# Norms, squares and first gates beside the neighbouring products, and a 64-token tile in two column groups

## The chip, the cores and the metric

The kernel runs on all eight cores of one Trainium2 chip. Each core computes 128 rows of the result, with all the rows of earlier tokens that these depend on; nothing is exchanged between cores. The time is device microseconds of the slowest core. TensorE is PE below, its weight loads PEld, VectorE DVE, ScalarE ACT, GpSimd POOL, and SyncE, which issues most transfers, SP.

## The reference, cut to what matters

Two layers over 512 tokens of width 1024. Everything is f32.

```python
def rms_norm(x, gain):
    return x * rsqrt(mean(x * x) + 1e-6) * gain
# layer 0: short convolution
b_gate, c_gate, u = split(rms_norm(x) @ w_in, 3)
x = x + (b_gate * conv3(c_gate * u)) @ w_out
# both layers: PEER, 8 heads, 16 of 16384 experts each
q = rms_norm(x) @ w_q; ... top 16 of pairs of key scores; gates = softmax
x = x + (gates * gelu(h @ u[experts].T)) @ v[experts]
# both layers: per-layer embedding
x = x + sigmoid(rms_norm(x) @ w_gate) * (p[i] @ w_proj)
# after layer 0: k, v = split(rms_norm(x) @ w_kv), k normed by head and rotated
# layer 1, ahead of PEER: dilated window attention, q from rms_norm(x) @ b_w_q, 24 heads
x = x + attention(q, k, v) @ w_o
```

## The kernel before, in words

**Tiles of tokens.** x lies with tokens on partitions, 128 to a tile. Layer 0 works on `SEEN`: two full tiles (near tokens) and a third in which only 64 rows are tokens (`KEYS = NEAR + FAR`, 320 in all); the convolution on four tiles (`CONV`, 450 columns); layer 1 on `OWN`, one tile. The router and the experts are computed over all 16384 experts, with gates that are zero where an expert was not picked.

**Products.** Weights come from HBM in chunks of 128 x 2048 f32 into five slots (`raw`). ACT rounds a chunk to a high part (`split_hi`, L242), DVE subtracts to get the low part (`split_lo`, L250), and PE makes three matmuls for one (`three`, L272 to L274: high by high, low by high, high by low). The left operand, the normed x turned so that its width lies on partitions, is in high and low slices too: eight slices of 128 (`h_hi`, `h_lo`). `product_turned` (L432) keeps the weights stationary and gives a turned result; `product_rows` (L472) keeps a tile of tokens stationary, streams 512 columns of weights, and takes two chunks (four slices each) for one bank of each tile; a chunk is done for every tile in turn, the 64-token one like a full one, and SP loads into a slot once the chunk five before it has been split. `ahead` (L260) sets the order on ACT and DVE: the split of chunk k+1 (k+2 with one tile), then what follows chunk k. The first chunk of the next product is split at the end of this one.

**Seams.** Each function opens blocks (`nc.Block()`), and at the end of one all engines meet. `norm` (L321) is a block of its own in front of each product: ACT squares each tile with a sum (L350), DVE and ACT make the inverse root (L352, L315 to L319), rows are scaled (L355, L371), PE transposes them (L387), and per slice ACT makes the high part (L361) and DVE the low (L377). `split_rows` (L397) does the same for the convolution's result, whose taps and gates DVE computes in `Conv.vector` (L1444) beside chunks 8 to 11 of the first product.

**Experts.** `expert_acts` (L764) multiplies by u, with the router beside it, and stores activations and gates to HBM. `expert_sum` (L1209) reads them back in sets of 8 x 128 experts (gates as `a_gate`), half a set h at a time: DVE gates (L1323), ACT and DVE split (L1298, L1330), and PE multiplies two chunks of v with each half. SP's first loads stand in `acts_and_gates_but_last` and `gates_last` (L865, L875), two chunks before the end of `expert_acts`. Of layer 0's sum, `add_turned` (L1381) brings the result back. `ple` (L1478) is the embedding: a product, the sigmoid, a small product, and x is added to.

## Time and profile before

| | us |
|---|---|
| median of three runs | 2117.43 |
| lowest, highest run | 2104.83, 2169.78 |
| the profiled execution, its own time | 2106.27 |
| its span on the slowest core (core 7) | 2104.5 |
| spans of the eight cores | 2083.7 to 2104.5 |

The profile is one execution, with the instructions of every engine over time. "Idle before" is the time an engine stood still ahead of an instruction, with what ended it; PEq and DVEq are the queues of these engines, where the meeting at a block's end shows. Matmul durations overlap: the distance between starts counts, not the duration. The times in the rows start with the span.

### The profile page before, as it was taken

The page shows a single profiled execution, that of the slowest core. Times are in us where ns is not written, and L with a number is a line of the kernel's source. Part 1 is how long each engine was busy: PE and PEld are TensorE (multiplying, and loading weights), DVE is VectorE, ACT ScalarE, POOL GpSimd, SP SyncE. Part 2 cuts the span into 40 slices and gives each one's busy share as a digit, 9 for nine tenths or more (in the row PEclk, how much of TensorE's full clock was granted, in tenths as well). Part 3 has the DMA queues.
Part 4 walks back from the last instruction along what each step waited for, and adds up shares of the span by engine and source line. Part 5 has one row for each costly group of instructions (what it writes and reads, how often), then busy time and mean ns, then how long its engine had stood idle before and what let it go on. Part 6 is the DMA issues. An engine that isn't in the chain of part 4 may idle for free. (4 is left out here: it accounts for less than half of the span.)

```text
span 2104.5 us, 27800 instructions; the slowest of 8 cores (2083.7 to 2104.5 us)
## 1 busy us (share of the span) xinstructions
PE 1920.2 (91%) x11056; PEld 1741.7 (83%) x11056; DVE 1346.2 (64%) x2314; ACT 1016.5 (48%) x1236; POOL 58.3 (3%) x51
## 2 busy tenths in 40 slices
PE   5977999999999995999999997797779999999997
PEld 4976999999999995999999996576567777777675
DVE  2273369989776653455545543546857778998886
ACT  4333353434777762333333333324455557867674
POOL 0000000001000000000000000000110101000000
PEclk9988999999999997999999998898878889999998
DMA  6222445555567679788887851143337888679994
GB/s 201 100 89 99 153 146 196 199 202 192 178 216 228 214 237 285 215 247 242 247 254 232 242 174 59 49 155 125 131 118 241 286 280 274 214 246 344 337 345 166
DMA packets 108032, 429.20 MB, mean 204 GB/s; under 512 B 8832, under 2 KB 64128, under 8 KB 65408
## 3 DMA queue, kind: packets, MB, share of 16 engines
q1 hardware_dynamic: 89056, 385.48, 56.9%
q10 hardware_dynamic: 18848, 41.95, 5.6%
q8 instruction: 88, 1.44, 0.3%
q14 instruction: 40, 0.33, 0.0%
HBM read 384.94 MB, written 42.47 MB: 203 GB/s over the span
## 5 line engine op out<-in xcount | busy, mean ns | idle before, releaser
L250 DVE TENSOR_TENSOR w_lo<-raw,w_hi 128x2048 fp32r<-128x2048 f32 x218 | 528.7, 2426 | 415.4 <-ACT w_hi L242 382.6
L242 ACT ACTIVATE w_hi<-raw 128x2048 fp32r<-128x2048 f32 x218 | 417.1, 1914 | 325.6 <-PE y L274 196.1
L274 PE MATMUL acc_pu<-h_hi_p,w_lo 128*128 128x320 f32 x1024 | 316.3, 309 | 0.0
L272 PE MATMUL y<-a_hi,w_hi 128*128 128x320 f32 x688 | 214.7, 312 | 23.3 <-DVE w_lo L250 15.1
L272 PE MATMUL acc_pu<-h_hi_p,w_hi 128*128 128x320 f32 x688 | 214.9, 312 | 1.3 <-PEq L608 1.2
L273 PE MATMUL y<-a_lo,w_hi 128*128 128x320 f32 x688 | 214.2, 311 | 0.0
L274 PE MATMUL y<-a_hi,w_lo 128*128 128x320 f32 x688 | 214.0, 311 | 0.0
L273 PE MATMUL acc_pu<-h_lo_p,w_hi 128*128 128x320 f32 x688 | 212.8, 309 | 0.0
L274 PEld LDWEIGHTS acc_pu<-h_hi_p,w_lo 128*128 128x128 f32 x1024 | 192.3, 188 | 0.0
L927 ACT ACTIVATE acts_ring<-acc_pu 128x320 f32<-128x320 f32 x128 | 56.1, 438 | 225.7 <-PE acc_pu L274 224.0
L272 PEld LDWEIGHTS y<-a_hi,w_hi 128*128 128x128 f32 x688 | 130.6, 190 | 23.8 <-DVE w_lo L250 15.3
L250 DVE TENSOR_TENSOR w_lo_v<-raw,w_hi_v 128x2048 fp32r<-128x2048 f32 x42 | 96.3, 2292 | 76.7 <-ACT w_hi_v L242 76.3
L242 ACT ACTIVATE w_hi_v<-raw 128x2048 fp32r<-128x2048 f32 x42 | 80.5, 1916 | 108.3 <-PE y L274 92.1
L272 PEld LDWEIGHTS acc_pu<-h_hi_p,w_hi 128*128 128x128 f32 x688 | 129.3, 188 | 1.7 <-issue 1.4
L273 PEld LDWEIGHTS y<-a_lo,w_hi 128*128 128x128 f32 x688 | 130.7, 190 | 0.0
L274 PEld LDWEIGHTS y<-a_hi,w_lo 128*128 128x128 f32 x688 | 130.6, 190 | 0.0
L273 PEld LDWEIGHTS acc_pu<-h_lo_p,w_hi 128*128 128x128 f32 x688 | 129.4, 188 | 0.0
L1074 DVE TENSOR_SCALAR hot<-iota,picks_turned 128x128 f32<-128x128 f32 x448 | 119.7, 341 | 0.0
L1175 PE MATMUL quad<-hot 128*128 128x128 f32 x896 | 110.0, 276 | 3.4 <-issue 2.6
L1175 PEld LDWEIGHTS quad<-hot 128*128 128x128 f32 x896 | 106.9, 191 | 7.0 <-issue 4.6
L272 PE MATMUL acc_pu<-h_hi_p,w_hi_pu 128*128 128x320 f32 x336 | 105.2, 313 | 0.0
L274 PE MATMUL y<-a_hi,w_lo_v 128*128 128x320 f32 x336 | 103.9, 309 | 0.0
(388 smaller groups left out, 4071.3 us busy)
## 6 DMA issues: line engine op xcount, KB each, us to landing
raw<-in_peer_u SPq DMA_DIRECT2D x128, 1024.0 KB, 7.3
raw<-in_peer_v SPq DMA_DIRECT2D x128, 1024.0 KB, 11.5
expert_acts<-acts_ring ACTq DMA_DIRECT2D x64, 320.0 KB, 4.3
expert_gates<-sub ACTq DMA_DIRECT2D x10, 2048.0 KB, 11.6
sub<-expert_acts SPq DMA_DIRECT2D x15, 1280.0 KB, 9.0
a_gate<-expert_gates SPq DMA_DIRECT2D x15, 1280.0 KB, 20.3
raw<-in_peer_wq SPq DMA_DIRECT2D x16, 1024.0 KB, 9.3
raw<-in_a_w_in SPq DMA_DIRECT2D x12, 1024.0 KB, 5.6
```

The source lines that it names most:

```text
L242: act.activation(self.hi(k), self.raw[:, c % RAW, :], ACT.Copy).then_inc(self.hi_ready, 1)
L250: eng.tensor_tensor(self.lo(k), self.raw[:, c % RAW, :], self.hi(k).bitcast(F32), ALU.subtract).then_inc(self.lo_of[c][0], 1)
L272: pe.matmul(out, lhi, rhi, start=first, stop=False)
L273: pe.matmul(out, lhi, rlo, start=False, stop=False)
L274: return pe.matmul(out, llo, rhi, start=False, stop=last)
L927: act.activation(ring[:, k % RING, b * W:(b + 1) * W], bank[n % 4][:, 0:W], ACT.Gelu).then_inc(out.sem, 1)
L1074: placed = dve.tensor_scalar(oh2[:, q % OHS, r, :], self.iota[:], turned[:, 1, t2:t2 + 1], turned[:, 2, t2:t2 + 1], ALU.is_equal, ALU.mult)
L1175: last = pe.matmul(token, oh1[:, q % OHS, r, :], oh2[:, q % OHS, r, :], start=True, stop=True)
```

## The change

- `norm` becomes `norm_parts`, whose parts run inside the product's block, in the product's own banks; PE waits for each slice (`ready`), not for the block. The high part of chunk 1 is made between the scaling and the slices on ACT, chunk 1's low part after them on DVE.
- The squares of all norms but the first are made by ACT at the end of the stage that last adds to x (`squares`), each after its tile's additions, and their sums are kept in `square_sums`.
- The convolution's taps run beside chunks 5 to 8, its gates and slices of the result beside 9 to 11, and the last two slices in the next product (`Last`).
- In `product_rows` with three tiles, the 64-token tile takes its high and low parts added up again (`h_far`) against the raw chunk, as plain f32 matmuls with 64 stationary columns; even slices write partitions 0 to 63 of the bank, odd ones 64 to 127, and DVE adds both halves. It is last in even chunks and first in odd ones. A slot of `raw` is then free when PE has done with the chunk.
- `expert_sum`: the first half set is gated at the end of `expert_acts` from gates still in SBUF where it can be, the activations of the second half are read before the stage ends, and the gating of h=2 and h=3 stands behind the splits of chunks 1 to 3.

PE, layer 0's embedding product (`acc_e`), from the transposes (`turn_e`, after: into `acc_e`'s banks) on. Before:

```order
L387 MATMUL turn_e<-ident,xn_e 128x128 x24
L341 UNCONDITIONAL_BRANCH
L525 UNCONDITIONAL_BRANCH
L272 MATMUL acc_e<-w_hi,h_hi_e 128x512
L273 MATMUL acc_e<-w_lo,h_hi_e 128x512
```

After, from the last matmuls of chunk 0's second tile to chunk 1:

```order
L282 MATMUL acc_e<-w_hi,h_lo_e 128x512
L280 MATMUL acc_e<-w_hi,h_hi_e 128x512
L281 MATMUL acc_e<-w_lo,h_hi_e 128x512
L282 MATMUL acc_e<-w_hi,h_lo_e 128x512
L616 MATMUL acc_e<-raw,h_far_e 64x512 x8
L280 MATMUL acc_e<-w_hi,h_hi_e 128x512
```

The two branches (end of the norm's block, start of the product's) are gone in the new order, and twelve matmuls a chunk for the third tile have become four; those of chunks 0 and 1 stand together.

DVE, the start of layer 0's expert sum (`sub`: activations and first gates, `a_lo`: low part of the gated activations, `w_lo`: of the weights). Before:

```order
L859 UNCONDITIONAL_BRANCH
L1310 UNCONDITIONAL_BRANCH
L1323 TENSOR_TENSOR sub<-sub 128x1280
L1330 TENSOR_TENSOR a_lo<-sub,a_hi 128x1280
L1323 TENSOR_TENSOR sub<-sub,a_gate 128x1280
L1330 TENSOR_TENSOR a_lo<-sub,a_hi 128x1280
L1323 TENSOR_TENSOR sub<-sub,a_gate 128x1280
L250 TENSOR_TENSOR w_lo<-raw,w_hi 128x2048
```

After:

```order
L872 TENSOR_TENSOR sub<-sub 128x4x288
L875 TENSOR_TENSOR sub<-sub 128x4x32
L973 UNCONDITIONAL_BRANCH
L1427 UNCONDITIONAL_BRANCH
L1443 TENSOR_TENSOR a_lo<-sub,a_hi 128x1280
L1436 TENSOR_TENSOR sub<-sub,a_gate 128x1280
L1443 TENSOR_TENSOR a_lo<-sub,a_hi 128x1280
L258 TENSOR_TENSOR w_lo<-raw,w_hi 128x2048
L258 TENSOR_TENSOR w_lo_v<-raw,w_hi_v 128x2048
L258 TENSOR_TENSOR w_lo<-raw,w_hi 128x2048
L1436 TENSOR_TENSOR sub<-sub,a_gate 128x1280 x2
```

The first gating moved in front of the block's end, and three weight splits in front of the gating of h=2.

The diff, cut:

```diff
+        if raw_read:
+            products, per = used
+            for k in range(total):
+                self.raw_free[self.chunks + k] = (products.sem, products.base + (k + 1) * per)
...
-            sp.wait_ge(*self.lo_of[c - RAW])
+            sp.wait_ge(*self.raw_free[c - RAW])
...
+        class Norm:
+            rows_made = made
+            def roots(act):
+                if made:
+                    return
+                for m, tile in enumerate(() if squared else tiles):
+                    if first:
+                        act.wait_ge(self.x_landed[tile].sem, 16)
+                    if m:
+                        act.wait_ge(sq.sem, sq.base + m)
+                    act.activation(junk[:], self.x(tile), ACT.Square, accum_out=ss[:, m:m + 1]).then_inc(sq.sem, 1)
+                act.wait_ge(root_in.sem, root_in.base + 1)
+                act.activation(t, v, ACT.Sqrt).then_inc(root.sem, 1)
+                act.wait_ge(inverse.sem, inverse.base + 1)
+                for m in range(1, n, 2):
+                    act.activation(xn[:, m, :], self.x(tiles[m]), ACT.Copy, scale=y[:, m:m + 1]).then_inc(scaled[1].sem, 1)
...
+            def highs(act):
+                if first:
+                    act.wait_ge(self.counter("gains_landed").sem, 16)
+                for k in range(DK):
+                    act.wait_ge(turned.sem, turned.base + k + 1)
+                    act.activation(h_hi[:, k, 0:room], bank[k][:, 0:room], ACT.Copy, scale=g[:, k:k + 1]).then_inc(hi_done.sem, 1)
...
+            def rows(dve):
+                if made:
+                    return
+                dve.wait_ge(sq.sem, sq.base + n)
+                dve.tensor_scalar(v, ss, 1.0 / D, EPS, ALU.mult, ALU.add).then_inc(root_in.sem, 1)
+                self.rsqrt_steps(dve, lambda: dve.wait_ge(root.sem, root.base + 1), v, y, t)
+                dve.sem_inc(inverse.sem, 1)
+                for m in range(0, n, 2):
+                    dve.tensor_scalar(xn[:, m, :], self.x(tiles[m]), y[:, m:m + 1], None, ALU.mult).then_inc(scaled[0].sem, 1)
...
+            def lows(dve):
+                if first:
+                    dve.wait_ge(self.counter("gains_landed").sem, 16)
+                for k in range(DK):
+                    dve.wait_ge(hi_done.sem, hi_done.base + k + 1)
+                    dve.scalar_tensor_tensor(h_lo[:, k, 0:room], bank[k][:, 0:room], g[:, k:k + 1], h_hi[:, k, 0:room].bitcast(F32),
+                                             ALU.mult, ALU.subtract).then_inc(lo_done.sem, 1)
...
+            def ready(eng, k):
+                eng.wait_ge(lo_done.sem, lo_done.base + k + 1)
...
+    def squares(self, act, span, junk, done, order=None):
+        sq = self.counter("norm_squares")
+        for n, m in enumerate(order or range(span.n)):
+            done(act, m)
+            if n:
+                act.wait_ge(sq.sem, sq.base + n)
+            act.activation(junk[:], self.x(span.tiles[m]), ACT.Square, accum_out=self.square_sums[:, m:m + 1]).then_inc(sq.sem, 1)
...
+                if norm and n == 0:
+                    norm.ready(pe, kk)
...
+                    if norm:
+                        norm.roots(act)
+                        if not self.led:
+                            self.split_hi(act, (done, 2), 0)
+                        self.split_hi(act, (done, 2), 1)
+                        norm.highs(act)
+                    self.ahead(total, lambda k: self.split_hi(act, (done, 2), k), evacuate, past=past)
...
+            order = lambda k: (far, *range(far)) if far and k % 2 else range(n)
...
+                    if norm:
+                        norm.roots(act)
+                        if norm.rows_made:
+                            norm.highs(act)
+                        self.split_hi(act, (done, n), 1)
+                        if not norm.rows_made:
+                            norm.highs(act)
+                    self.ahead(total, lambda k: self.split_hi(act, (done, n), k), follow, self.slots[0] - 1, past)
+                    if squares:
+                        self.squares(act, span, junk, lambda act, m: act.wait_ge(out.sem, out.base + total * n // 2 - n + place(1, m)), order(1))
...
+                            for m in order(k):
+                                dve.wait_ge(done.sem, done.base + n * k + place(k, m))
+                                of_m = bank[j % sets * n + m]
+                                if m == far:
+                                    finish(dve, j, m, of_m[0:FAR, :], slice(0, FAR), False).then_inc(far_first.sem, 1)
+                                    dve.wait_ge(far_first.sem, far_first.base + j + 1)
+                                    finish(dve, j, m, of_m[FAR:2 * FAR, :], slice(0, FAR), True).then_inc(out.sem, 1)
+                                else:
+                                    finish(dve, j, m, of_m[:], slice(0, P), False).then_inc(out.sem, 1)
...
+                    if norm:
+                        norm.rows(dve)
+                        norm.lows(dve)
+                        if far:
+                            norm.ready(dve, DK - 1)
+                    if far:
+                        dve.tensor_tensor(h_far[:], h_hi[:, :, far_at].bitcast(F32), h_lo[:, :, far_at].bitcast(F32),
+                                          ALU.add).then_inc(far_made.sem, 1)
+                    if far and heads:
+                        heads.clear(dve, far).then_inc(far_first.sem, 1)
+                    if norm:
+                        self.split_lo(dve, 1)
+                    self.ahead(total, lambda k: self.split_lo(dve, k, (done, n)), evacuate, self.slots[1] - 1, past)
...
+                    if norm:
+                        norm.turns(pe)
...
-                        for m in range(n):
+                        for m in order(k):
                             if k % 2 == 0:
-                                pe.wait_ge(out.sem, out.base + (k // 2 - sets) * n + m + 1)
+                                pe.wait_ge(out.sem, out.base + (k // 2 - sets) * n + (m + 1 if heads else place(1, m)))
+                            if m == far:
+                                if k == 0:
+                                    pe.wait_ge(far_made.sem, far_made.base + 1)
+                                for kk in range(DK // 2):
+                                    w = slice(kk * 512, (kk + 1) * 512)
+                                    h = k % 2 * (DK // 2) + kk
+                                    columns = slice(h % 2 * FAR, (h % 2 + 1) * FAR)
+                                    last = pe.matmul(bank[k // 2 % sets * n + m][columns, :], h_far[:, h, :],
+                                                     self.raw[:, (self.chunks + k) % RAW, w], start=h < 2, stop=h >= DK - 2)
+                                last.then_inc(done.sem, 1)
+                                continue
...
+                                if norm and m == 0 and k < 2:
+                                    norm.ready(pe, h)
...
+    def gate_first(self, dve, sub, gt, first_in, quad_out, nq):
+        acts, gates, _ = self.first_loads(sub)
+        last = SEEN.width // GT - 1
+        gated = self.counter("a_gated")
+        acts = acts.rearrange("p i (c t) -> p i c t", t=GT)
+        dve.wait_ge(first_in.sem, first_in.base + 32)
+        dve.tensor_tensor(acts[:, :, 0:last], acts[:, :, 0:last],
+                          gates.rearrange("p c (i t) -> p i c t", t=GT)[:, :, 0:last], ALU.mult).then_inc(gated.sem, 1)
+        dve.wait_ge(quad_out.sem, quad_out.base + nq)
+        dve.tensor_tensor(acts[:, :, last], acts[:, :, last], gt[:, last % 2, 0:4, :], ALU.mult).then_inc(gated.sem, 1)
...
-                        for r in range(2):
+                        first_acts, first_gates, next_acts = self.first_loads(sub)
+                        for r in range(RING):
                             sp.wait_ge(ring_sem[r].sem, ring_sem[r].base + 16)
                         sp.wait_ge(g_stored[0].sem, g_stored[0].base + 16 * (last // 2 + 1))
                         sp.wait_ge(g_stored[1].sem, g_stored[1].base + 16 * (last // 2))
                         sp.dma_start(first_acts, acts[0:4].rearrange("i p t -> p i t")).then_inc(first_in.sem, 16)
+                        a_in = self.counter("a_in0")
+                        sp.dma_start(next_acts, acts[4:8].rearrange("i p t -> p i t")).then_inc(a_in.sem, 16)
...
-                    def gates_last():
-                        first_acts, first_gates = self.first_loads(sub)
-                        sp.wait_ge(g_stored[1].sem, g_stored[1].base + 16 * (last // 2 + 1))
-                        sp.dma_start(first_gates[:, last:last + 1, :], gates[last:last + 1, :, 0:4, :].rearrange("c p i t -> p c (i t)")).then_inc(first_in.sem, 16)
...
+                        for stored in () if span.by_rows else g_stored:
+                            sp.wait_ge(stored.sem, stored.base)
...
+                            if k == 1:
+                                a_gate(2)
+                                a_gate(3)
                             if k % 2:
                                 a_split(k // 2 + 2)
+                            if k % 2 and k > 1:
                                 a_gate(k // 2 + 3)
                         for h in range(2):
                             a_gate(h)
                             a_split(h)
-                        a_gate(2)
...
+                    self.squares(act, span, junk, lambda act, m: act.wait_ge(added.sem, added.base + 2 * m + 2))
...
                     def vector(dve, k, out):
-                        if k < DK:
+                        if k > DK:
+                            gate(dve, 2 * (k - DK - 1), out)
+                            low(dve, 2 * (k - DK - 1))
+                        first = 2 * (k - DK // 2 - 1)
+                        if not 0 <= first < DK:
                             return
-                        if k == DK:
+                        if first == 0:
                             dve.wait_ge(taps_sem.sem, taps_sem.base + 16)
-                            dve.wait_ge(out.sem, out.base + gates_from)
-                        first = 2 * (k - DK)
+                        dve.wait_ge(out.sem, out.base + DK + first + 2)
...
+                class Last:
+                    rows_made = True
+                    def roots(act):
+                        pass
+                    def highs(act):
+                        high(act, DK - 2)
+                    def rows(dve):
+                        gate(dve, DK - 2)
+                    def lows(dve):
+                        low(dve, DK - 2)
...
+                self.product_rows("cout", o_hi, o_lo, SEEN, 4, a["a_w_out"], next_src, self.add_to_x(SEEN), squares=True,
+                                  norm=lambda ctx, bank: Last)
```

## Rows read from the trace of the kernel before

**Rows 1.** The page, part 1: busy us, share of the span, instructions of each engine.
```profile
PE 1920.2 (91%) x11056; PEld 1741.7 (83%) x11056; DVE 1346.2 (64%) x2314; ACT 1016.5 (48%) x1236; POOL 58.3 (3%) x51
```
**Rows 2.** Windows of core 7: stretch, us, engines busy, granted clock, DMA share, GB/s.
```profile
187.40:203.80 16.40, 4.45 (x25) 4.24 (x25) 7.40 (x17) 8.88 (x17) 0.21 (x1) 0.71 0.00 0
...
800.10:832.30 32.20, 9.07 (x48) 8.83 (x48) 9.64 (x7) 8.67 (x7) 0.00 (x0) 0.69 0.95 272
832.30:1277.80 445.50, 445.43 (x3024) 445.18 (x3024) 226.99 (x123) 151.45 (x91) 0.00 (x0) 1.00 0.76 225
1277.80:1302.40 24.60, 9.28 (x50) 8.84 (x49) 12.34 (x26) 11.59 (x22) 0.52 (x1) 0.68 0.00 0
...
1404.40:1438.10 33.70, 33.68 (x144) 27.04 (x144) 17.09 (x24) 11.89 (x11) 0.00 (x0) 1.00 0.46 156
```
**Rows 3.** Timeline before the router's product: start us, us, engine, line, operation.
```profile
188.59 1.06 ACT L350 ACTIVATE junk_p<-x_rest 128x1024 f32<-128x1024 f32 x1 [7.61 <-PEq L481]
...
192.14 0.17 DVE L367 TENSOR_SCALAR stat_p<-stat_p 128x3 f32<-128x3 f32 x1 [4.04 <-ACT junk_p L350]
...
194.51 4.42 PE L387 MATMUL turn_p<-ident,xn_p 128*128 128x128 f32 x24 [7.13 <-DVE xn_p L371]
...
198.82 4.29 DVE L377 SCALAR_TENSOR_TENSOR h_lo_p<-turn_p,gains,h_hi_p 128x384 fp32r<-128x384 f32 x8 [3.71 <-ACT h_hi_p L361]
...
203.78 0.61 PE L272 MATMUL acc_pq<-h_hi_p,w_hi 128*128 128x320 f32 x1 [4.85 <-PEq L341]
```
**Rows 4.** Timeline before the convolution's first product.
```profile
24.80 5.36 DVE L377 SCALAR_TENSOR_TENSOR h_lo_c<-turn_c,gains,h_hi_c 128x512 fp32r<-128x512 f32 x8 [0.98 <-ACT h_hi_c L361]
...
30.87 0.71 PE L272 MATMUL acc_cin<-h_hi_c,w_hi 128*128 128x450 f32 x1 [6.20 <-PEq L341]
```
**Rows 5.** Timeline between the convolution's two products.
```profile
139.63 0.44 ACT L455 ACTIVATE cub<-acc_cin 128x320 f32<-128x320 f32 x1 [3.08 <-PE acc_cin L274]
...
146.31 2.99 ACT L404 ACTIVATE h_hi_c<-cub 128x320 fp32r<-128x320 f32 x8 [6.24 <-PEq L439]
146.81 3.31 DVE L410 TENSOR_TENSOR h_lo_c<-cub,h_hi_c 128x320 fp32r<-128x320 f32 x8 [1.02 <-ACT h_hi_c L404]
...
150.79 0.76 PE L272 MATMUL acc_cout<-w_hi,h_hi_c 128*128 128x512 f32 x1 [11.19 <-PEq L400]
```
**Rows 6.** Timeline at the expert sum's start, and a DMA issue's KB and us to landing.
```profile
801.76 2.08 SPq L1258 DMA_DIRECT2D a_gate<-expert_gates  x1
...
816.14 1.49 DVE L1323 TENSOR_TENSOR sub<-sub,a_gate 128x1280 f32<-128x1280 f32 x1 [8.05 <-DMA a_gate<-expert_gates]
...
828.63 1.49 DVE L1323 TENSOR_TENSOR sub<-sub,a_gate 128x1280 f32<-128x1280 f32 x1 [8.17 <-DMA a_gate<-expert_gates]
830.04 2.28 DVE L250 TENSOR_TENSOR w_lo<-raw,w_hi 128x2048 fp32r<-128x2048 f32 x1
...
a_gate<-expert_gates SPq DMA_DIRECT2D x1, 640.0 KB, 14.4
```
**Rows 7.** Timeline before the router's product of layer 1, one tile.
```profile
1569.86 1.97 PE L387 MATMUL turn_p<-ident,xn_p 128*128 128x128 f32 x8 [6.11 <-DVE xn_p L371]
...
1573.66 0.76 PE L272 MATMUL acc_pq<-w_hi,h_hi_p 128*128 128x512 f32 x1 [1.83 <-PEq L341]
```
**Rows 8.** Timeline of matmuls of 512 columns, split, then plain f32; weight load beside.
```profile
1620.95 0.43 PE L274 MATMUL acc_pu<-w_hi_pu,h_lo_p 128*128 128x512 f32 x1
1621.21 3.32 PE L1150 MATMUL acc_pu<-raw,h_whole 128*128 128x512 f32 x6
...
1633.29 0.43 PE L273 MATMUL acc_pu<-w_lo_pu,h_hi_p 128*128 128x512 f32 x1
1633.30 0.22 PEld L274 LDWEIGHTS acc_pu<-w_hi_pu,h_lo_p 128*128 128x128 f32 x1
```
**Rows 9.** Windows of core 7, then of core 0, layer 1's expert activations.
```profile
1650.00:1700.00 50.00, 49.38 (x171) 33.95 (x168) 39.03 (x89) 25.80 (x23) 6.54 (x1) 0.81 0.87 280
...
1650.00:1700.00 50.00, 46.11 (x187) 33.19 (x185) 41.31 (x82) 26.45 (x24) 6.55 (x1) 0.97 0.81 296
```

322 lines of the change are left out of this document (177 added, 145 removed).

## The prediction

> **What bounds the kernel now.** I read the page first. TensorE (PE) is busy in 91% of the span and no other engine in more than 64% [rows 1]; busy time is no proof of a limit, so next came the page's row of PE's busy tenths, its low digits, and windows cut at them [rows 2]. In the long stages PE is never idle: from 832.3 to 1277.8 us it is busy 445.4 of 445.5 us. Between two stages it stands still: some 11 us between the convolution's two products [rows 5], 16.4 us before the router's product of layer 0 with 4.5 us of transposes in it, 32.2 us at the start of the expert sum with 9.1 us of work, 24.6 us before the embedding's gate with 9.3. These seams are what the change can shorten; in a stage where PE is full, only fewer or shorter matmuls help. Last I read each seam's timeline for the chain in it [rows 3 to 7].
>
> **The seam with a norm over three tiles** (before the router's product, the embedding's and v; [rows 3]). Before: DVE adds the last product to x, a block ends, ACT squares three tiles (188.59 to 192.14), a chain of small operations makes the inverse roots, rows are scaled, PE transposes from 194.51, ACT and DVE make eight high and eight low slices, DVE's from 198.82 for 4.29 us, a block ends, PE starts at 203.78. After: two of the three squares run beside the product's end (in the embedding's tail beside DVE's own adds), so 3.55 us become the one square that waits for the last tile, 3.55/3 = 1.2 us: 2.3 us less. And PE starts behind the first low slice, 4.29/8 = 0.54 us after 198.82, not behind the eighth and a block's end: 203.78 - 199.36 = 4.4 us less. The remaining slices come every 0.54 us, while three matmuls of a restarting PE take at least as long, so they hide. ACT now makes the next chunk's high part, 1.9 us, between the scaling and the slices; PE's 24 transposes take 4.4 us, and the slices need the last tile's eight, so it hides. What is queued behind the new waits on DVE is the low part of chunk 1, wanted only after chunk 0 (7 us of PE and more). So 6.7 us for each of three seams: 20.1 us.
>
> **The first norm** [rows 4]. Same early start: the first low slice ends at 24.80 + 5.36/8 = 25.5, PE starts there and not at 30.87: 5.4 us. The squares stay, there is nothing to hide them in.
>
> **Between the convolution's products** [rows 5]. The taps move to chunks 5 to 8, where a chunk has 450 columns and lasts longer; a chunk of 320 columns keeps only its gating and two slices. After PE's last product (139.6) there remain ACT's copy of the last bank (to 140.07), two high slices at 2.99/8 = 0.37, one low slice at 3.31/8 = 0.41 and a block's end, 0.67 (from 146.81 + 3.31 to 150.79). That is 142.1 and not 150.79: 8.7 us. The last two slices are made during the first tiles of the next product, which wants slice 6 only in chunk 1.
>
> **The start of the expert sum** [rows 6]. PE multiplies chunk 0 (9.1 us [rows 2]), then waits until 832.3 for chunk 1, because DVE's first weight split (830.04) is queued behind the gating of h=2, and that waits for a transfer (828.63). After, the splits of chunks 1 to 3 come ahead of that gating, and the first gating is done in the stage before. Chunk 1 then waits for the gates of h=1: they were issued at 801.76 and landed after 14.4 us, at 816.1. The activations' half that was issued in front of them is gone from this place (it is read with the others around 779), which lets them land some 3 us earlier, about 813.5. Behind them come the gating 1.49, ACT's high 1.27, chunk 1's high part 1.9, DVE's low part 2.28: PE starts chunk 1 near 820.5 and not at 832.3. I take 11 us; 6 if the transfer lands no sooner and the moved reads delay the stage before, 16 if it lands five earlier still.
>
> **The small seams.** With one tile, PE can start behind its own transposes: 1571.83 and not 1573.66 [rows 7], 1.8 us, and again at the last embedding. For q, DVE is the bound, and its first low part comes 0.9 us sooner. With 0.2 us of the squares: 4.7 us.
>
> **The 64-token tile** (four products of 144 matmuls: conv out, embedding, v, k). At full granted clock k's 144 matmuls take 33.7 us, 0.234 us each [rows 2], so the tile's 48 take 11.2 us. They become 16 of plain f32. The trace has plain f32 matmuls of 512 columns only over all 128 columns of the array: two records each, six in 3.32 us with the last at 0.70, so 0.524 us from one to the next where neighbours of the split kind are at 0.26 [rows 8]: twice as long a record, four units an f32 matmul against three for a split one. One after another: 16 x 4 x 0.234 = 15.0 us, 3.8 more than now. With two neighbours in the two column halves side by side: 7.5 us, 3.7 less. No row has two column groups at once. Bounds for the four: 15 us gained; 15 lost if they go in turn; 43 lost if the 0.22 us weight load of each of 128 records lies open as well (128 x 0.22 = 28 on top). I take side by side, because nothing in the operands stands against it: neighbours write different partitions and read different slices. A change between the widths costs once the drain of a matmul, 0.43 - 0.26 = 0.17 us [rows 8], 16 times, 2.7 us. The tile's extra work (h_far, one more add) falls to DVE, busy 17.1 of 33.7 us in k's product, the fullest of the four [rows 2]. Net 12.3 us.
>
> The Trainium skill speaks both ways. Its page TensorE: Matmul & The Clock Gate (Part 3, packing) says that a weight load overlaps running matmuls only when the row group differs; two column groups share the rows. The trace disagrees for the full array: a load starts within 0.01 us of the matmul before its own [rows 8]. By that rule the loads would lie open, which is the lower bound just given. The page TensorEngine Tiling (Key Properties) lets different tiles load and multiply in parallel, and asks for a drain when the mode changes; that is the case I take.
>
> **The sum.** 20.1 + 5.4 + 8.7 + 11 + 4.7 + 12.3 = 62.2 us, all on the path, since PE is the bound on both sides of each seam. From the profiled execution's 2106.3 us (span 2104.5): 2044.1, say 2044. That execution is 11 us under the median of the three runs, 2117.4, and 1.5 over the lowest; I hold to its state. Raw chunks that PE now reads itself are released by the product, not by the split: each is wanted five chunks later, so the loads hide.
>
> **Rivals.**
> A, the two column groups go in turn. For it: no row shows them at once. Then the tile costs 15 + 2.7 us more: 2106.3 - 49.9 + 17.7 = 2074. With open weight loads, 2102.
> B, the tile works, but the seams give half: where PE starts early it is paced by slices and restarts at half clock anyway, and the expert sum is held by transfers (the DMA share is 0.95 from 800.1 to 832.3 [rows 2]). 2106.3 - 25 - 12.3 = 2069. Against it: the slices' pace is in the rows, and half clock costs the same before and after.
> C, slower than before: the granted clock. From 1650 to 1700 core 7 is granted 0.81 where core 0 has 0.97 [rows 9], for the same work. If fuller seams brought that into layer 0's long stages, each us there would cost 1/0.81 - 1 = 0.235 us: from 265 us of them on the gain is gone; over the expert sum alone, 445.5 us, it is 105: 2149. Against it: that stage is full now, at 1.00 [rows 2], and the seams add some 3% of density to the whole. The Trainium skill (TensorE: Matmul & The Clock Gate, Part 1) says that a die's cores drop to a lower clock once three of them run dense matmuls; by it the drop would hold in layer 0 now, and the trace shows 1.00 there.
> D, the early starts do nothing, because the waits on all eight slices fall in the first tile: in the row products only slices 0 to 3 are read in chunk 0, and each wait stands ahead of its own slice. Without them the norms give 6.9 + 0.2 + 0.9 us and the first norm nothing: 2106.3 - 62.2 + 3 x 4.4 + 5.4 + 3.6 = 2066.
>
> **How the numbers follow.** Forecast (the steps as summed, within 14 us) 0.69; A 0.14; B 0.07; D 0.06; C 0.04. The predicted time is that of the likeliest, 2044, its own range 2028 to 2060: up if the transfer lands late (5) and the small terms halve (9), down if it lands early (5), the drains cost nothing (3) and the shorter seams keep the full clock where PE now restarts low (the seam before the router is granted 0.71 [rows 2]; an estimate, 1 to 2 us in each of six). To leave out no more than 2 in 10 the range takes in A, with the run's own scatter: 2026 to 2078. A measurement of this kernel tells about 2%, 42 us, from no change. The forecast passes that nearly whole, of B a little: faster 0.71. A, B and D mostly stay inside it: same 0.25. C: slower 0.04.
>
> **What would show it.** In the profile after: PE's first matmul of the first product near 25.5; cout near 142; seams with three tiles 9 to 10 us from the last to the first matmul, not 16.4; chunk 1 of the expert sum some 20 us behind the last product of the stage before, not 32; each product with the 64-token tile 96 split matmuls and 32 records of f32, starts of neighbours overlapping, some 33 us with its slow start, not 36. It is wrong if f32 records follow at 0.47 us without overlap, if PE waits for h_far or for a low part in chunk 1, or if the granted clock of layer 0's stages falls under 1.00.

## The result

The changed kernel takes 2028.0 us (median of 7 runs, 2025.1 to 2058.0) against 2117.4 (7 runs, 2104.8 to 2270.3): 0.961 of the time before, 95% interval 0.9585 to 0.964. In two later measurements, each beside its own runs of the kernel before, it gave 0.956 (0.952 to 0.960) and 0.969 (0.963 to 0.974). The forecast was 2044, range 2026 to 2078. The median is inside the range, but 0.039 of the 2105 us of a run before is a gain of 82 us, and the sum said 62: 20 us of gain were not in it.

In the first profile of the changed kernel the cores 2, 3, 6 and 7 were granted less clock than the others; its lines are taken from core 0. What [rows 1, 2] showed of the kernel before, for the changed one: the first part of the page, of its slowest core, and windows of core 0 (stretch, us, busy us of PE, PEld, DVE, ACT, POOL with their instructions, granted clock, DMA share, GB/s):

```profile
PE 1914.7 (93%) x10992; PEld 1723.8 (84%) x10992; DVE 1355.3 (66%) x2330; ACT 1015.0 (49%) x1236; POOL 60.1 (3%) x53
```
```profile
24.90:131.40 106.50, 106.50 (x576) 100.07 (x576) 54.65 (x90) 36.12 (x44) 0.00 (x0) 1.00 0.32 112
133.80:163.40 29.60, 29.57 (x128) 19.90 (x128) 16.09 (x15) 9.83 (x9) 0.00 (x0) 1.00 0.41 142
163.40:174.20 10.80, 5.12 (x25) 4.80 (x24) 4.59 (x11) 6.49 (x10) 0.95 (x1) 0.68 0.86 255
768.80:788.00 19.20, 9.21 (x49) 8.96 (x48) 6.76 (x5) 7.09 (x6) 0.00 (x0) 0.82 0.93 289
788.00:1233.30 445.30, 445.23 (x3024) 444.97 (x3024) 228.40 (x124) 153.20 (x92) 0.00 (x0) 1.00 0.69 231
1233.30:1250.00 16.70, 7.59 (x49) 7.17 (x49) 9.31 (x20) 10.69 (x17) 1.47 (x2) 0.80 0.40 151
1333.10:1363.30 30.20, 30.19 (x128) 19.86 (x128) 21.06 (x30) 11.68 (x11) 0.00 (x0) 1.00 0.40 140
```

The full part of the expert sum takes 445.3 us as before; the stretches around it shrank. The seam before the router's product was 16.4 and is 10.8, the one before the embedding was 24.6 and is 16.7, the expert sum's start 32.2 and 19.2 (before on core 7, after on core 0). In the timeline of the first of them, TensorE (PE) now starts behind the first low slice, as [rows 3] was read:

```profile
168.94 5.04 PE L398 MATMUL acc_pq<-ident,xn_p 128*128 128x128 f32 x24 [5.46 <-DVE xn_p L383]
...
172.87 2.00 ACT L373 ACTIVATE h_hi_p<-acc_pq,gains 128x384 fp32r<-128x384 f32 x4 [1.84 <-PE acc_pq L398]
173.49 1.14 DVE L390 SCALAR_TENSOR_TENSOR h_lo_p<-acc_pq,gains,h_hi_p 128x384 fp32r<-128x384 f32 x2 [3.94 <-ACT h_hi_p L373]
...
174.25 0.39 PE L280 MATMUL acc_pq<-h_hi_p,w_hi 128*128 128x320 f32 x1 [0.27 <-DVE h_lo_p L390]
```

Two things are to be seen. From the first transpose to the first product matmul it is 5.3 us, and in [rows 3] it was 9.3. And that first matmul lasts 0.39 us where before it lasted 0.61: it runs at the higher of the two clocks at once.

Where the time went, stage by stage. Each number is the median over eight cores of the time from the first to the last start of a stage's matmuls, or of the seam in front of it; "after" is the changed kernel in the profile of its first repetition (`after_again`). The seam before v includes the embedding's small product (8.0 us in both), the embedding's gate runs to the first matmul of that product, and q's seam starts with the last transpose of k.

| stage or seam | before | after | gain | the sum had |
|---|---|---|---|---|
| to the first matmul | 30.4 | 25.1 | 5.3 | 5.4 |
| conv's first product | 109.0 | 106.5 | 2.5 | 0 |
| seam to conv's out product | 11.5 | 2.5 | 9.0 | 8.7 |
| conv's out product | 35.7 | 30.9 | 4.8 | 3.1 |
| seams before router, embedding, v | 16.9, 24.6, 27.4 | 11.1, 17.8, 20.3 | 19.7 | 20.1 |
| router's product | 58.1 | 56.8 | 1.3 | 0 |
| end of expert activations to end of expert sum | 477.5 | 466.4 | 11.1 | 11 |
| embedding's gate, v, k | 37.8, 35.8, 33.3 | 30.9, 29.8, 29.8 | 16.4 | 9.2 |
| q: seam, product | 5.2, 46.3 | 2.7, 45.0 | 3.8 | 0.9 |
| layer 1: router's seam, its product, last embedding | 10.3, 24.7, 23.8 | 7.8, 22.9, 20.5 | 7.5 | 3.6 |

The seams of three tiles came out within an us of the sum (the router's gave 5.8 us, the others 6.8 and 7.1, where the step had 6.7 for each), and the expert activations of layer 0 (524.3 and 524.0) did not move. The gains add up to 81.4 us (the median core as a whole: 81.3) and the last column to 62. Two places that are not in the table about cancel: from q's product to the first scores 11.9 us became 13.7, and layer 1's expert activations went from 255.6 to 253.6. Most of what the sum lacks stands in the rows of products, which were meant to keep their length or to gain by the tile alone. (The expert sum varies by core, from 464.4 to 471.2 us after; by means its gain is 9.0.)

### The profile page after: what moved, and what is told of

Same layout as the page of the kernel before. It is cut to its first block and busy times, and to the rows that moved or that the text cites. A ratio compares the mean times of both kernels' runs of the same rounds, so it can differ in the third digit from the quotient of the medians.

```text
span 2056.2 us, 27607 instructions; the slowest of 8 cores (2016.1 to 2056.2 us)
## 1 busy us (share of the span) xinstructions
PE 1914.7 (93%) x10992; PEld 1723.8 (84%) x10992; DVE 1355.3 (66%) x2330; ACT 1015.0 (49%) x1236; POOL 60.1 (3%) x53
## 5 line engine op out<-in xcount | busy, mean ns | idle before, releaser
L282 PE MATMUL acc_pu<-h_hi_p,w_lo 128*128 128x320 f32 x1024 | 321.0, 313 | 0.0
L282 PEld LDWEIGHTS acc_pu<-h_hi_p,w_lo 128*128 128x128 f32 x1024 | 197.7, 193 | 0.0
L281 PE MATMUL acc_pu<-h_lo_p,w_hi_pu 128*128 128x320 f32 x336 | 105.1, 313 | 0.0
## 6 DMA issues: line engine op xcount, KB each, us to landing
sub<-expert_acts SPq DMA_DIRECT2D x15, 1280.0 KB, 10.1
```

The costliest lines, as they stand in the source:

```text
L281: pe.matmul(out, lhi, rlo, start=False, stop=False)
L282: return pe.matmul(out, llo, rhi, start=False, stop=last)
```

## Experiments

**The changed kernel again**, unchanged, as measure.

> The changed kernel once more, unchanged, as the measure for the runs beside it. Both theories: 0.961 of the kernel before, some 2026 us. Theory 1 (the 20 us beyond the forecast are restarts of TensorE at full clock instead of half): on an undisturbed core the products that follow the shortened seams (first product, conv out, embedding, v) have granted clock 1.00 from their first us. Theory 2 (the 20 us come from a part of layer 1 that happened to run at a higher clock): layer 1 from the router's product on takes at least 10 us less than before.

2017.7 us, ratio 0.956 (0.952 to 0.960). Where a product lost its time shows when its first 24 matmuls are parted from the rest (medians of the eight cores, us from start to start; `wait_all_slices` is an experiment further down):

| product | first 24: before | changed kernel | `wait_all_slices` | the rest: before | changed kernel | `wait_all_slices` |
|---|---|---|---|---|---|---|
| conv's first | 6.9 | 5.2 | 7.2 | 102.0 | 101.2 | 101.2 |
| conv's out | 8.0 | 7.2 | 7.5 | 27.8 | 23.6 | 23.6 |
| router's | 5.5 | 4.1 | 6.2 | 52.7 | 52.7 | 52.7 |
| embedding's gate | 8.3 | 5.6 | 7.9 | 27.8 | 23.6 | 23.6 |
| v | 8.1 | 5.8 | 8.2 | 27.7 | 24.0 | 24.0 |
| k (hardly an idle before it) | 5.7 | 5.8 | 5.8 | 27.7 | 24.0 | 24.0 |
| layer 1: router's | 8.1 | 6.8 | 7.8 | 16.5 | 16.1 | 16.1 |

The 5.7 us from the first matmul of the embedding's gate on, core 0: before, 13 matmuls fall into them at a granted clock of 0.50, in the changed kernel all 24 at 1.00:

```profile
1303.00:1308.70 5.70, 5.63 (x13) 4.46 (x14) 2.29 (x1) 1.80 (x1) 0.00 (x0) 0.50 0.59 194
1260.10:1265.80 5.70, 5.62 (x24) 4.43 (x24) 5.67 (x9) 3.33 (x7) 0.00 (x0) 1.00 0.01 4
```

Theory 1 holds for the first product, the router's, the embedding's gate and v. Conv's out product it had wrong: six of the eight cores still start it at half clock (core 0), two at full clock (core 3):

```profile
135.72 0.65 PE L280 MATMUL acc_cout<-w_hi,o_hi_c 128*128 128x512 f32 x1 [2.23 <-PEq L448]
136.16 0.63 PE L281 MATMUL acc_cout<-w_lo,o_hi_c 128*128 128x512 f32 x1
```
```profile
134.87 0.47 PE L280 MATMUL acc_cout<-w_hi,o_hi_c 128*128 128x512 f32 x1 [2.23 <-PEq L448]
135.18 0.39 PE L281 MATMUL acc_cout<-w_lo,o_hi_c 128*128 128x512 f32 x1
```

The first 24 are 10 us in all. The rest of a product has the tile in it, and one thing more: the matmuls of conv's first, conv's out, the embedding's gate and layer 1's router follow one another a little closer in the changed kernel (0.227 us and not 0.233 with 512 columns), at full clock in both, 2.5 us in all. It is so in every variant below too, whatever the tile's form or the start; what does it stays open. Theory 2 falls: layer 1 from the router's product on took 6.8 us less (513.6 and 506.7), not 10, and 2 of them lie in its expert activations.

**The tile in the split form.** To isolate the form, the 64 columns go through the three split matmuls, in one column group; DVE's two adds take 32 rows each.

```diff
-    last = pe.matmul(bank[...][columns, :], h_far[:, h, :], self.raw[...], start=h < 2, stop=h >= DK - 2)
+    last = self.three(pe, bank[...][0:FAR, :], h_hi[:, h, far_at], h_lo[:, h, far_at],
+                      hi[:, w], lo[:, w], h == 0, h == DK - 1)
```

> The 64-token tile is multiplied in the three-matmul split form again (48 matmuls of 64 columns, one column group, one after another), everything else as in the changed kernel. Theory 1 (side by side, 16 records in 3.58 us, so 7.2 us a tile against 48 x 0.227 = 10.9): each of the four products 3.6 us longer, the whole 14 us slower, some 2040. Theory 2 (the tile is worth the 6 us by which the convolution's out product became shorter): 24 us slower, 2050. Theory 3 (the tile's form gives nothing, the products are shorter by the clock alone): within 3 us of the changed kernel.

0.964 (0.960 to 0.969) beside 0.956. By stage (medians): the out product 33.5 against 30.9, the embedding 34.4 against 30.9, v 33.4 and k 33.4 against 29.8: 13.3 us for four. The out product's first 24 matmuls, which hold nothing of the tile, had more cores at full clock in this profile (median 6.4 us, not 7.2); its rest is 27.1 against 23.6 us, 3.5 us like the others, so the tile's form is worth 14 us. Theory 1, and theories 2 and 3 fall. Of the 4.8 us by which the out product shrank 3.5 are the tile's, and the rest has another cause.

**f32 in turn.** The same records (the profile shows an f32 matmul as two), but those of a chunk all in one column group.

```diff
-    columns = slice(h % 2 * FAR, (h % 2 + 1) * FAR)
+    columns = slice(k % 2 * FAR, (k % 2 + 1) * FAR)
...
-    start=h < 2, stop=h >= DK - 2)
+    start=kk == 0, stop=kk == DK // 2 - 1)
```

> The 64-token tile stays in plain f32, but all records of one chunk go to the same column group, so that neighbours don't fall into different groups. Theory 1 (the two groups really multiply side by side): a record then starts 0.45 us after the one before instead of 0.22, 32 records take 14.3 us instead of 7.2, the four products 28 us more, some 2054. Theory 2 (two records are fast because 64 columns are a narrower load, not because of the second group): no change, within 3 us of the changed kernel. Theory 3 (weight loads of one group lie open, 0.13 us each): 128 x 0.13 = 17 us on top of the 28.

0.966 (0.961 to 0.970); each of the four products is 3.5 us longer, 14 and not 28. The timelines of core 0, 16 records of conv's out product, in the changed kernel and in this one:

```profile
139.48 3.65 PE L616 MATMUL acc_cout<-raw,h_far_cout 128*64 128x512 f32 x16
143.06 0.50 PE L280 MATMUL acc_cout<-w_hi,o_hi_c 128*128 128x512 f32 x1
```
```profile
139.91 5.42 PE L616 MATMUL acc_cout<-raw,h_far_cout 128*64 128x512 f32 x16
145.26 0.50 PE L280 MATMUL acc_cout<-w_hi,o_hi_c 128*128 128x512 f32 x1
```

Alternating groups take 3.58 us for 16 records of 0.59 us each, so they do lie side by side: record by record they start in pairs, less than 0.01 us apart, and each pair 0.43 us behind the last, 0.22 us a record. In turn they take 5.35, not twice 3.58. Inside one group the records start 0.43 us apart, each with its weight load,

```profile
140.39 0.14 PEld L616 LDWEIGHTS acc_cout<-raw,h_far_cout 128*64 128x64 f32 x1 [0.29 <-issue]
140.82 0.14 PEld L616 LDWEIGHTS acc_cout<-raw,h_far_cout 128*64 128x64 f32 x1 [0.29 <-issue]
141.25 0.14 PEld L616 LDWEIGHTS acc_cout<-raw,h_far_cout 128*64 128x64 f32 x1 [0.29 <-issue]
```

and in the middle the last four records of one chunk's group start beside the first four of the next's: 12 steps of 0.43 us for 16 records. Theory 1 is right in its mechanism and had the price double: it forgot that the odd chunk begins with the far tile, so the two groups meet back to back. Theory 3 falls, as the loads lie inside the 0.43.

**PE waits for all eight slices**, in `product_rows` and in `product_turned`.

```diff
-    norm.ready(pe, kk)
+    norm.ready(pe, DK - 1)
```

> TensorE waits for all eight low slices ahead of its first matmul after each norm, nothing else is undone. Theory 1 (the early start is worth the time of the seven slices behind the first, 7/8 of 4.3 us in a seam of three tiles): 3 seams x 3.8, the first norm 7/8 x 5.4 = 4.7, the conv's out product 0.4, two one-tile seams and q 1 each: 19 us slower, some 2045. Theory 2 (my rival D: the slices are not what TensorE waits for, it would stall on later ones anyway): under 4 us. Theory 3 (longer idle brings the half-clock restart back): 19 and another 1 to 2 us in each of four seams, 25 us.

0.973 (0.968 to 0.978), by the two ratios 36 us slower than the changed kernel, so theory 3, and by more than it said. By stage, in the order of the program: the waits are 4.7, 2.3, 3.7, 3.7, 4.0, 2.3 (q), 1.8 and 1.8 us longer, 24 together, and all products behind them but q's are longer too, by 2.0, 0.3, 2.1, 2.2, 2.4, 1.0 and 0.6 us, though nothing in them was touched. In the products of layer 0 and v all of it lies in the first 24 matmuls (the table above). q's is 1.2 us shorter: it waits for DVE's weight splits either way, as the part on the prediction shows. The windows of the router's product and of v on core 0, here and in the changed kernel beside it:

```profile
190.00:247.80 57.80, 57.79 (x384) 57.53 (x384) 18.05 (x8) 19.17 (x22) 0.00 (x0) 0.98 0.36 128
1334.10:1366.90 32.80, 32.71 (x128) 21.76 (x128) 18.70 (x40) 7.40 (x6) 0.00 (x0) 0.92 0.28 96
```
```profile
177.70:234.80 57.10, 57.08 (x384) 56.31 (x384) 21.78 (x15) 21.72 (x28) 0.00 (x0) 1.00 0.38 138
1311.70:1341.80 30.10, 30.10 (x128) 19.84 (x128) 22.30 (x46) 9.87 (x12) 0.00 (x0) 1.00 0.35 115
```

The same 128 records take 32.8 us at 0.92 and 30.1 at 1.00. The first matmuls behind the longer wait are at half clock (the router's):

```profile
189.95 0.60 PE L280 MATMUL acc_pq<-h_hi_p,w_hi 128*128 128x320 f32 x1 [3.73 <-DVE h_lo_p L390]
190.35 0.47 PE L281 MATMUL acc_pq<-h_lo_p,w_hi 128*128 128x320 f32 x1
```

**An idle without other work.** Eight memsets on GpSimd hold PE ahead of conv's out product.

```diff
+    for i in range(8):
+        if i:
+            pool.wait_ge(held.sem, i)
+        pool.memset(spare[:], 0.0).then_inc(held.sem, 1)
...
+    pe.wait_ge(held.sem, 8)
```

> TensorE is held ahead of the convolution's out product by eight memsets on GpSimd (some 0.95 us each), nothing else changes and no work of another engine is added to the path. Theory 1 (a product that starts behind a long idle runs its first us at half clock, and this is part of what the shortened seams gave): the product starts some 6 us later and is itself 2 to 2.5 us longer from its first to its last matmul, records of 0.63 us at its start; 8 us in all. Theory 2 (an idle costs its own length and no more): 6 us, the product unchanged in length.

The seam grew from 2.5 to 10.4 us and the product from 30.9 to 32.5 (medians), with half-clock records at its start:

```profile
142.00 0.79 PE L280 MATMUL acc_cout<-w_hi,o_hi_c 128*128 128x512 f32 x1 [10.11 <-POOL spare L561]
142.59 0.63 PE L281 MATMUL acc_cout<-w_lo,o_hi_c 128*128 128x512 f32 x1
```

Theory 1, but with less than its 2 to 2.5 us. Not all of the 1.6 is the restart: four cores had a lower clock later in the product. The first 24 matmuls alone took 7.9 us on the mean of the cores, against 6.8 in the changed kernel: 1.1 us. The changed kernel's own product has two lengths, 29.2 and 30.9 us, on different cores of one run (first 24: 5.6 and 7.2), so its short seam of 2.5 us keeps the clock on some of them only, and against those the hold costs 2.3. This run, and the next three, were on a chip whose cores 2 and 3 ran 40 us behind the others (before: 2136.8 us), where the changed kernel was not run; their times (2076.2, 2076.4, 2071.3 and 2057.8) are read against one another, and each against the changed kernel by stage only.

**The third group's gating first.**

```diff
-    if k == 1:
-        a_gate(2)
-        a_gate(3)
+    if k == 1:
+        a_gate(3)
...
+    a_gate(2)
     self.ahead(total, lambda k: self.split_lo(dve, k), follow)
```

> In the expert sum the gating of the third group of activations stands ahead of the weight splits of chunks 1 to 3 again, as before the change. Theory 1 (as the prediction has it: DVE's first weight split is then queued behind a transfer that lands some 10 us after the one for the second group): chunk 1 starts 7 to 8 us later than in the changed kernel, the whole 7 us slower. Theory 2 (the move of the reads, not the order on DVE, is what helped): within 2 us of the changed kernel.

From the end of the expert activations to the end of the expert sum it takes 476.0 us (mean of eight cores) against 467.5 in the changed kernel, and 468.5 and 466.9 in the runs before and behind this one on the same chip: 8.5 us, theory 1. DVE's timeline on core 0 is the one of [rows 6]:

```profile
786.87 1.49 DVE L1443 TENSOR_TENSOR a_lo<-sub,a_hi 128x1280 fp32r<-128x1280 f32 x1 [1.34 <-ACT a_hi L1413]
796.73 1.49 DVE L1436 TENSOR_TENSOR sub<-sub,a_gate 128x1280 f32<-128x1280 f32 x1 [8.37 <-DMA a_gate<-expert_gates]
798.14 2.28 DVE L258 TENSOR_TENSOR w_lo<-raw,w_hi 128x2048 fp32r<-128x2048 f32 x1
```

So of the gain here nearly all is the order on DVE's queue.

**Squares inside the norms.** `squared=False` for each norm, and the calls in the products, in y's return and in the embedding's tail taken out.

> The squares of every norm are made inside the norm again, none beside the neighbouring product. Theory 1 (the prediction's 2.3 us for each of three seams of three tiles, plus what a longer idle does to the clock at the restart, 0 to 2 us each): 7 to 13 us slower. Theory 2 (the squares were hidden anyway, or the new places hold the products' ends as long as the old ones held the norms): under 3 us.

The seams before the router, the embedding and v are 1.6, 2.2 and 2.9 us longer, 6.7 together where the prediction had 6.9. The medians of the products behind them are 0.8, 2.0 and 0.7 us longer, but not by a restart: their first 24 matmuls take 4.1, 5.7 and 5.8 us, as in the changed kernel, and the time is lost later, on cores of this chip at a lower clock. So theory 1 at the low end of its range, without its term for the clock: 1.6 to 2.9 us more of idle did not bring the slow restart back. PE stood still longer ahead of its transposes here, not between them and the product.

**Beyond the change: weights first.** The code shows that chunks 0 and 1 both read the first group of activations. Chunk 1 waits only because its weight splits are queued behind the second group:

```profile
781.09 1.49 DVE L1436 TENSOR_TENSOR sub<-sub,a_gate 128x1280 f32<-128x1280 f32 x1 [7.81 <-DMA a_gate<-expert_gates]
782.62 1.27 ACT L1413 ACTIVATE a_hi<-sub 128x1280 fp32r<-128x1280 f32 x1 [10.86 <-DVE sub L1436]
783.79 1.89 ACT L250 ACTIVATE w_hi<-raw 128x2048 fp32r<-128x2048 f32 x1
...
785.72 2.29 DVE L258 TENSOR_TENSOR w_lo<-raw,w_hi 128x2048 fp32r<-128x2048 f32 x1 [0.31 <-ACT w_hi L250]
...
788.07 0.64 PE L280 MATMUL y<-a_hi,w_hi 128*128 128x320 f32 x1 [5.44 <-DVE w_lo L258]
```

(changed kernel, core 0). The edit on DVE; ACT has the same:

```diff
-    for h in range(2):
-        a_gate(h)
-        a_split(h)
+    a_gate(0)
+    a_split(0)
+    self.split_lo(dve, 1)
+    self.split_lo(dve, 2)
+    a_gate(1)
+    a_split(1)
...
```

> A step beyond the change: at the start of the expert sum ACT and DVE split the weights of chunks 1 and 2 ahead of the second group's activations, whose transfer they otherwise wait for with the splits queued behind. Theory 1 (chunk 1 waits for the chain gating 1.49, high part 1.27, weight's high 1.89, weight's low 2.29 behind the landing): the two weight steps leave the chain, chunk 1 starts 2.5 to 3 us earlier, and with an idle of 3 us instead of 5.5 perhaps at full clock, 1.4 us more: 3 to 4.5 us faster. Theory 2 (the start of the expert sum is held by the transfers as a whole): no change, a wait some chunks later takes the gain back.

The expert sum itself, from its first to its last matmul, took 460.1 us and takes 452.7. PE is full from its first matmul on (core 4):

```profile
776.60:810.00 33.40, 33.40 (x211) 33.40 (x212) 20.08 (x11) 11.16 (x8) 0.00 (x0) 0.92 0.97 301
```

7.4 us, more than theory 1 said, which let chunk 1 wait for the second group still. Theory 2 falls: no later wait takes it back.

**Beyond the change: keeping PE awake.** 16 small matmuls of the identity ahead of each norm's transposes (not of the first and q's), and 12 ahead of layer 0's expert sum.

```diff
+    for _ in range(0 if made or first else 16):
+        pe.matmul(bank[DK - 1][:, 0:P], self.ident[:], self.iota[:], start=True, stop=True)
```

> Added work that computes nothing: 16 small matmuls (128x128, some 0.22 us each at half clock) on TensorE ahead of the transposes of each norm but the first and q's, 12 ahead of the expert sum of layer 0; the rest as in the changed kernel. Theory 1 (what the shorter seams gave beyond their length is clock, and there is some left): the 17 transposes on which the first high slice waits take 2 us instead of 3.9, so each seam of three tiles is 1.5 to 1.9 us shorter, the two of one tile 0.5 to 1, the expert sum's first chunk 1.3: 6 to 8 us faster. Theory 2 (the clock follows the time since the idle began, whatever TensorE does): no gain, the seams as they are. Theory 3: the added matmuls outlast the wait and push the transposes: up to 1 us slower in each of five seams.

> Both steps beyond the change in one kernel: the small matmuls ahead of the transposes and the expert sum, and the weight splits of chunks 1 and 2 ahead of the second group's activations (which alone shortened the expert sum by 7 us on undisturbed cores). Theory 1: the two add up, 7 and 6 to 8, some 13 to 15 us under the changed kernel, 0.950 of the kernel before. Theory 2 (fuller seams bring a lower granted clock in layer 1, or more transfers collide): the two give less than 8 together.

> The changed kernel unchanged, on the same chip as the two others, as their measure. 0.956 to 0.961 of the kernel before.

On one chip: 0.965 (0.962 to 0.969) with the small matmuls, 0.959 (0.956 to 0.963) with both steps, 0.969 (0.963 to 0.974) for the changed kernel. The small matmuls alone can't be told from no change; with both, the kernel is 0.991 of the changed one, 2015.5 us against 2034.3. On the median core of the two profiles it is 9.8 us (2003.6 and 2013.4), and the weights' order accounts for it: 461.9 to 450.5 in the expert sum; the other 9 us between the two medians lie with the slowest cores and stay unexplained. Theory 3 held for most seams: each small matmul is two records, so 16 lasted 5.4 us and pushed the transposes, which then ran at full clock (core 0). The router's seam took 11.4 us on five cores and 9.8 on three, the two seams of one tile became 1.2 us longer:

```profile
166.57 5.44 PE L395 MATMUL acc_pq<-iota,ident 128*128 128x128 f32 x32 [2.32 <-PEq L523]
171.85 2.78 PE L400 MATMUL acc_pq<-ident,xn_p 128*128 128x128 f32 x24
```

**Seven instead of sixteen**, with the weights' order as in the kernel with both steps.

> As the kernel with both steps, but 7 small matmuls ahead of each norm's transposes instead of 16 (which took 5.4 us and pushed the transposes by 2 us). Theory 1 (TensorE at full clock makes the 17 transposes ahead of the first slice faster, if it is not made late): the 7 take 2.4 us and end before the first scaled tile is there; the transposes run at half clock for their first us and then at full, so each seam of three tiles is 1 to 1.5 us shorter than the changed kernel's 11.1, 17.8 and 20.6, and the whole is 0.952 to 0.957 of the kernel before. Theory 2 (the clock does not rise in so short a stretch): seams as in the changed kernel, transposes at half clock to their end.

0.957 (0.951 to 0.962), beside its own runs of the kernel before; from the 0.959 with sixteen it can't be told. The cores disagree: on core 4 the transposes took 3.19 us, and the three seams 9.7, 15.2 and 18.8 us in place of some 11.1, 17.8 and 20.3; on core 0 the same code gave 5.31 us and no gain in the router's seam.

```profile
165.09 2.90 PE L395 MATMUL acc_pq<-iota,ident 128*128 128x128 f32 x14 [2.32 <-PEq L523]
168.22 3.19 PE L400 MATMUL acc_pq<-ident,xn_p 128*128 128x128 f32 x24 [0.24 <-DVE xn_p L383]
```
```profile
167.86 2.03 PE L395 MATMUL acc_pq<-iota,ident 128*128 128x128 f32 x14 [2.32 <-PEq L523]
170.99 5.31 PE L400 MATMUL acc_pq<-ident,xn_p 128*128 128x128 f32 x24 [1.10 <-DVE xn_p L383]
```

On core 0 the 14 records were over 1.1 us before the first scaled tile, on core 4 only 0.2. All eight cores part that way: five with a gap under 0.5 us had transposes of 3.1 to 3.5 us, three with 0.9 to 1.1 had 5.2 to 5.3. But those three also ran the small matmuls themselves sooner (2.0 to 2.3 us, the others 2.7 to 3.3): core 0 was granted 1.00 up to 168 us and 0.50 from 170 on, core 4 0.50 from 166 and 1.00 from 170 on. Both theories held in part. Whether the gap decides or the moment at which the clock fell stays open.

## Why the prediction was right, and where it fell short

- **Three-tile seams** (20.1): 19.7 measured, and both halves of it apart: the squares 6.7 of 6.9, the early start 11.4 of 13.2 (the longer waits before router, embedding and v). The 1.6 us between the 18.1 and the 19.7 show in neither.
- **First norm** (5.4): 5.3. **Between conv's products** (8.7): 9.0; the move of taps, gating and slices into longer chunks hid all that the step said. (Its own terms, 140.07, twice 0.37, 0.41 and 0.67, add up to 141.9 and not 142.1, a gain of 8.9.)
- **Expert sum's start** (11): 11.1 by medians, 9.0 by means. The gates' transfer landed 10.1 to 14.7 us after its issue, by core (median 10.8, before 14.6), where the forecast had 11.7. The order on DVE was rightly named as the cause, but I did not see that chunk 1 never needed the second group.
- **Small seams** (4.7): mis-sized. q's seam gave 2.5 and not 0.9, layer 1's router seam 2.5 and not 1.8, the last embedding 3.3 and not 1.8, of which 0.9 is the restart. In q's product PE starts early and at full clock, and then stands still behind chunk 0 for chunk 1's low part, which the prediction had named as a sign of being wrong (core 0):

```profile
1390.69 0.40 PE L282 MATMUL acc_q<-w_hi,h_lo_a 128*128 128x512 f32 x1
...
1393.52 0.50 PE L280 MATMUL acc_q<-w_hi,h_hi_a 128*128 128x512 f32 x1 [2.43 <-DVE w_lo L258]
```

  With one tile chunk 0 is only 12 matmuls, 2.6 us and not 7. The first 24 matmuls take 8.4 us, before 8.2; the product's gain of 1.3 us comes later, from its waits for DVE, which bound it before and after.
- **64-token tile** (12.3): 14 measured by undoing it alone. Side by side is right, 3.58 us for 16 records where the step had 3.75. A change of width costs some 0.15 us where it had 0.17: an estimate, from k's 29.8 us less 95 steps of 0.232 and twice 3.58, which leaves 0.6 for four changes. What the Trainium skill says in TensorE: Matmul & The Clock Gate (Part 3), that a weight load overlaps matmuls only in another row group, is not what these traces show: loads of 0.14 us share the rows with running matmuls and cost nothing. What the Trainium skill says in TensorEngine Tiling (Key Properties), that different tiles load and multiply in parallel, agrees with the pairs 0.01 us apart.
- **The step that failed** stands under rival B: "half clock costs the same before and after". It doesn't, and by it the sum had nothing for the restarts. Behind the long idle the first matmuls of a product ran at half clock; behind the shortened one they run at full clock, or fewer of them at half. In a seam with transposes the idle that counts is the one behind them, 4.85 us in [rows 3] and 0.27 now: the transposes themselves still start low (5.0 us for 24, against 2.8 at full clock). By the first 24 matmuls this is 1.7 us for the first product, 0.7 for conv's out, 1.4 for the router's, 2.6 for the embedding's gate, 2.4 for v and 1.3 for layer 1's router: 10 us, which the range had allowed for (6 to 12, in six seams). `wait_all_slices` brings most of it back with the waits. The other 9 us that the sum lacked by stage: 3.5 in the small seams, 2.5 by the closer matmuls whose cause is open, 1.7 for the tile, 1.3 in q's product. So the forecast was near because the steps it had were sound; 2.5 of the 19 us it missed were neither foreseen nor explained.
- **Rivals.** A fell (in turn would have shown 5.35 us for 16 records). B fell, though conv's out product does restart at half clock on six of eight cores, as B had it. C fell as a cause: in the two repetitions of the changed kernel the expert activations of layer 0 last 524.0 us on every core, before 524.3. In its first profile cores 2, 3, 6 and 7 had 533.4 to 533.6, and on the chip of `held_cout` cores 2 and 3 had some 550; since the same kernel also runs without it, the seams alone don't bring it; how often it comes in either kernel was not measured. D fell, and its price was too small: its 22 us are about the waits that came back (24), but undoing the early start costs 36, since the half-clock restarts come back with them (the products are 9 us longer together).

## What to carry to other kernels

A seam costs its own length and then the restart: count for each product behind it what its first records take at half clock, and look whether the shortened seam still brings that. With one tile, look also whether the second chunk's splits are ready when an early start reaches them: q's product lost there what its full clock had gained. Where an engine's queue waits for a transfer, ask of each piece behind it whether it needs that transfer; the weights of two chunks here did not, and moving their splits gave 7 us. A tile that fills half the columns can run its f32 matmuls in pairs, even and odd slices of the contraction in the two column halves, and add the halves at the end.

## What the runs showed of the hardware

- Plain f32 records with 64 stationary columns start 0.43 us apart within one column group. When neighbours alternate they start in pairs less than 0.01 us apart, a pair every 0.43; a run of one group followed by a run of the other still overlaps where they meet (5.35 us for 8 and 8, not 7.2).
- After an idle of 2.2 us (conv's out product) the clock was held on two cores and not on six (29.2 or 30.9 us for the same product); after 3.7 us (the router's product of `wait_all_slices`) and 10.1 us (conv's out product) of it, the matmuls began at half clock. A restart cost 1.1 to 2.6 us of the first 24 matmuls.
- The first matmul of the expert sum came 4.7 to 12.0 us behind the stage before on different cores of one and the same kernel; on core 0 with 12.0 us DVE's first gating had waited for the gates' read until 7 us behind that stage's end. That is more scatter from one place than most of the steps above are worth.
